# Two groups of scratch stores of an input projection, begun on the sync engine's queue instead of the scalar engine's

## The chip, the cores and the metric

One Trainium2 chip, one core. The metric is the device time of one execution in microseconds (us), the median of several runs. TensorE (PE in the profile) multiplies, VectorE (DVE), ScalarE (ACT) and GpSimd (POOL) work elementwise, SyncE (SP) only begins DMA transfers. SP and ACT each begin DMAs on a queue of their own (SPq, ACTq).

## What is computed

An encoder layer over 3,072 tokens (2,048 of a sample, 1,024 of a prompt), all in float32: a modulation, an input projection, two sequence mixers, an output projection with a layer norm, a mixture of 16 experts, and a second layer norm. The part that matters here:

```python
proj = h @ w_in[i]
z, xbc, dt_raw, u = jnp.split(proj, [...])
y_ssd = _ssd_mixer(z, xbc, dt_raw, ...)      # depthwise conv + chunked scan
y_s5 = _s5_mixer(u, lam_re, lam_im, log_step, b_re, b_im, c_re, c_im, ...)
...
    lam_bar = jnp.exp(lam * step)            # in _s5_mixer, for each direction
    b_bar = ((lam_bar - 1.0) / lam)[..., None] * b_in
    bu = jnp.einsum('blgi,gpi->blgp', ugc, b_bar)
    _, states = lax.associative_scan(_diag_recurrence, (lam_bar..., bu), axis=1, reverse=reverse)
    y = y + jnp.real(jnp.einsum('blgp,gip->blgi', states, c_out))
```

The second mixer (`_s5_mixer`) needs tables that hang on its parameters alone: powers of `lam_bar` times `b_bar` and `c_out`. They are worked out for 16 pairs of channel groups, beside the input projection, and put into scratch memory in HBM.

## The kernel before

The function `project` does the projection in six stretches `m` = 0 to 5 of 512 tokens (m = 0 to 3 is the sample, 4 and 5 the prompt). Each stretch is 20 tiles on TensorE (`tile`, L569): eight of 512 columns for the convolution's channels (index `c`), then four groups `a` of 128 tokens with three tiles each: two halves of z (264 columns) and one of u (512 columns). Tiles go round a ring of four PSUM banks, which ScalarE empties (`take`, L653). After each group TensorE transposes rows (`turn_rows`, L576) and ScalarE copies them out (`take_rows`, L664). At the end of a sequence (m = 3 and m = 5, `ends`) comes a fifth, two-row `turn_rows`/`take_rows`. VectorE does the convolution of the first eight tiles and scales the next stretch's input.

Beside it the tables of the 16 pairs are made, one pair `p` at a time, from m = 2 on:

- GpSimd, `prepare(p)` (L512), 22 instructions in three thirds, all written into single buffers: the weights `pre` (128x512 operations, the first 6), the end `e` (128x544, the next 6), the turn rows `turn` (128x256 and smaller, the last 10). The first third waits until TensorE has transposed the weights of pair p-1 (`w_turned`), the second until the kernel products of p-1 are done and e of p-1 is stored (`e_stored`, L534), the last until the turn rows of p-1 are stored (`turn_stored`, L541).
- TensorE, `turn_weights(p)` (L586, matmuls on L594), waits for the first third; `kernel_of(p)` (L597, matmuls on L605) waits for the second.
- ScalarE, `take_weights(p)` (L673) and `take_kernel(p)` (L696), empties both and begins the stores.

Where this happens in a stretch is laid down by `hooks`: `turn_weights` of a stretch's four pairs stands after c = 1, after c = 5, after group a = 0 and after group a = 2 (`turn_at`), and `kernel_of` one tile further, which comes to after c = 2, after c = 6, after group a = 1 and after group a = 3 (`kernel_at`). The four are called hook 0 to 3 below. On hooks 2 and 3 three whole tiles lie between the two, and the last instruction before a hook's `kernel_of` is then a u tile.

In the kernel before, ScalarE begins all stores of the tables: `store_turn(p - 1)` right after `take_weights(p)`, so at `turn_at[p]`; `store_e(p)` at the start of `take_kernel(p)`, ahead of its own four copies (L704). Each of the two is four DMAs. SyncE's program (L442 to L473) begins the projection's own transfers in a fixed order: for each m the input of m+1 (L449), the store of bc (L454), and for each group z (L458), u (L460) and the rows xb (L464), each behind a wait for the engine that makes it. ScalarE and SyncE both end with waits for their stores; then comes the next block (`decays`, L752).

Of the kernel before, what the change touches and what calls it, by code (L numbers as in the profile page):

```python
# [38 lines left out]
CT = CONV_CH // P  # L39
# [7 lines left out]
G5, CH5, N5 = 32, 16, 64  # L47
PAIRS = G5 // 2
T5 = 16
C_S, C_P = SAMPLE // T5, PROMPT // T5  # L50
C_ALL = C_S + C_P
# [343 lines left out]
def project(nc, C, S, x_t, conv_w, conv_b, zs, bc, xb, u, tables, w_pack, e_pack, turn_pack, kernels):  # L395
# [11 lines left out]
    with ExitStack() as ctx:  # L407
# [12 lines left out]
        pre, e, turn, t1, t2, wt, lags, unbroken = (work[:, at[n]:at[n + 1]] for n in range(len(sizes)))  # L420
# [5 lines left out]
        pads, prepared, w_turned, w_taken, kernel_mm, lags_taken = (  # L426
            S(n) for n in ("pads", "prepared", "w_turned", "w_taken", "kernel_mm", "lags_taken"))
        w_stored, lags_stored = S("w_stored"), S("lags_stored")
        e_stored, turn_stored = S("e_stored"), S("turn_stored")
        PREP = 22  # L430
        hooks = [(m, after) for m in range(2, NWIDE) for after in (1, 5, CT + 2, CT + 8)]
        assert len(hooks) == PAIRS
        turn_at, kernel_at = ({(m, after + n): p for p, (m, after) in enumerate(hooks)} for n in (0, 1))
# [6 lines left out]
        with nc.Block() as block:  # L440
            @block.sync
            def _(sp):  # L442
                sp.dma_start(cw[:], conv_w).then_inc(conv_here, 16)
                sp.dma_start(cb[:], conv_b).then_inc(conv_here, 16)
                load_tables(sp)
                for m in range(NWIDE):
                    if 1 <= m < NWIDE - 1:
                        sp.wait_ge(product, m * TILES)
                        sp.dma_start(C.x_t[:, (m + 1) % 2], x_t[m + 1]).then_inc(C.x_here[(m + 1) % 2], 16)  # L449
                    lo = HALO if m in starts else 0  # L450
                    hi = SPAN if m in ends else WIDE
                    at = m * WIDE - HALO
                    sp.wait_ge(activated, (m + 1) * CT)
                    sp.dma_start(bc[:, :, at + lo:at + hi].rearrange("c p n -> p c n"), out[:, SSD // P:CT, lo:hi]).then_inc(bc_stored, 16)  # L454
                    for a in range(TPW):
                        n = m * TPW + a
                        sp.wait_ge(emptied, m * TILES + CT + 3 * a + 2)
                        sp.dma_start(zs[n * P:(n + 1) * P, :], z_out[:, n % 2, :]).then_inc(z_stored[n % 2], 16)  # L458
                        sp.wait_ge(emptied, m * TILES + CT + 3 * a + 3)
                        sp.dma_start(u[n * P:(n + 1) * P, :], u_out[:, n % 2, :]).then_inc(u_stored[n % 2], 16)  # L460
                        b = blocks_before(m) + a
                        skip = lo if a == 0 else 0
                        sp.wait_ge(rows_ready, b + 1)
                        sp.dma_start(xb[at + a * P + skip:at + (a + 1) * P, :], rows[skip:P, b % 2, :]).then_inc(rows_stored[b % 2], 16)  # L464
                    if m in ends:
                        b = blocks_before(m) + TPW
                        sp.wait_ge(rows_ready, b + 1)
                        sp.dma_start(xb[at + WIDE:at + SPAN, :], rows[0:HALO, b % 2, :]).then_inc(rows_stored[b % 2], 16)
                sp.wait_ge(bc_stored, NWIDE * 16)
                for j in range(2):  # L470
                    sp.wait_ge(z_stored[j], NT // 2 * 16)
                    sp.wait_ge(u_stored[j], NT // 2 * 16)
                    sp.wait_ge(rows_stored[j], uses(blocks_before(NWIDE), j) * 16)  # L473
# [178 lines left out]
            def _(act):  # L652
# [11 lines left out]
                def take_rows(m, a):  # L664
                    b = blocks_before(m) + a
                    n = min(P, SPAN - a * P)
                    act.wait_ge(turned, b + 1)
                    if b >= 2:
                        act.wait_ge(rows_stored[b % 2], b // 2 * 16)
                    act.activation(rows[0:n, b % 2, 0:4 * P], turned_to[0][0:n, :], ACT.Copy)  # L670
                    act.activation(rows[0:n, b % 2, 4 * P:XB * P], turned_to[1][0:n, 0:(XB - 4) * P], ACT.Copy).then_inc(rows_ready, 1)

                def take_weights(p):  # L673
                    act.wait_ge(w_turned, p + 1)
                    act.wait_ge(w_stored, p * 16)
                    act.wait_ge(lags_stored, p * 32)
                    for r in range(2):
                        act.activation(wt[:, r * 4 * P:(r + 1) * 4 * P], prep_bank[r][:, :], ACT.Copy).then_inc(w_taken, 1)
                    act.wait_ge(w_taken, (p + 1) * 2)
                    act.dma_start(w_pack[p], wt).then_inc(w_stored, 16)  # L680

                def store_e(p):
                    by = e.rearrange("p (d r n) -> p d r n", r=2, d=2)
                    for g in range(2):
                        for d in range(2):
                            act.dma_start(e_pack[p, d, :, :, g], by[g * N5:(g + 1) * N5, d, :, d * CH5:d * CH5 + T5 * CH5]).then_inc(e_stored, 16)

                def store_turn(p):
                    act.wait_ge(prepared, (p + 1) * PREP)
                    by = turn.rearrange("p (d a c) -> p d a c", a=3, d=2)  # L690
                    for g in range(2):
                        for d in range(2):
                            lo = C_P * (1 - d)
                            act.dma_start(turn_pack[p, d, :, :, g], by[g * N5:(g + 1) * N5, d, :, lo:lo + C_ALL + 2]).then_inc(turn_stored, 16)

                def take_kernel(p):  # L696
                    act.wait_ge(kernel_mm, p + 1)
                    store_e(p)
                    n = LAGS * CH5
                    parts = ((slice(0, CH5), slice(0, SELF)), (slice(AHEAD, AHEAD + CH5), slice(SELF, n)))  # L700
                    by_group = lags.rearrange("i (g n) -> i g n", g=2)
                    for g in range(2):
                        for strip, cols in parts:
                            act.activation(by_group[strip, g, cols], prep_bank[g][strip, cols], ACT.Copy).then_inc(lags_taken, 1)  # L704
                    act.wait_ge(lags_taken, (p + 1) * 4)
                    for strip, cols in parts:
                        act.dma_start(kernels[p].rearrange("g i n -> i g n")[:, :, cols], by_group[strip, :, cols]).then_inc(lags_stored, 16)

                def beside(m, n):
                    if (m, n) in turn_at:  # L710
                        take_weights(turn_at[m, n])
                        if turn_at[m, n]:
                            store_turn(turn_at[m, n] - 1)
                    if (m, n) in kernel_at:
                        take_kernel(kernel_at[m, n])

# [2 lines left out]
                for m in range(NWIDE):  # L719
# [7 lines left out]
                    for a in range(TPW):  # L727
                        n, r = m * TILES + CT + 3 * a, m * TPW + a
# [12 lines left out]
                        take_rows(m, a)  # L741
                    if m in ends:
                        take_rows(m, TPW)
                store_turn(PAIRS - 1)
                act.wait_ge(w_stored, PAIRS * 16)
                act.wait_ge(lags_stored, PAIRS * 32)
                act.wait_ge(e_stored, PAIRS * 64)
                act.wait_ge(turn_stored, PAIRS * 64)
    S.clear()

# [1685 lines left out]
```

## Time and profile before

| | us |
|---|---|
| median of 3 runs (lowest, highest) | 3451.01 (3445.44, 3454.47) |
| the profiled execution: its own time | 3446.31 |
| the profiled execution: its span | 3444.5 |
| PE busy | 3055.4 (89%) |
| DVE, ACT, POOL busy | 1359.4, 656.8, 1128.6 |
| the projection, about 60 to 777 us of the span: PE busy | 703.95 of 717.00 |

The span is from the first to the last instruction; the execution's own time has 1.8 us around it. Times of single instructions below are from the span's start.
### The profile page before, as it was taken

The numbers are of one execution on the slowest core, as the hardware profiler recorded it, in microseconds if no ns is written. First come the engines' busy times: TensorE is split into PE (matmuls) and PEld (weight loads), VectorE is DVE, ScalarE is ACT, GpSimd is POOL, SyncE is SP. The second block draws the span as 40 slices with busy tenths as digits, with TensorE's granted clock in tenths as the row PEclk, the third lists the DMA queues.
The fourth block names the chain that finished last, engine by engine and source line by source line (L and its number), as shares of the span: only waits on it lengthen the run. The fifth ranks groups of instructions, "written<-read, shape, count | busy, mean of one in ns | idle before, by whom it ended". The sixth has DMA issues, their size and how long they took to land. (4 is left out here: it accounts for less than half of the span.)

```text
span 3444.5 us, 33772 instructions
## 1 busy us (share of the span) xinstructions
PE 3055.4 (89%) x10120; PEld 1608.6 (47%) x10121; DVE 1359.4 (39%) x1919; ACT 656.8 (19%) x1362; POOL 1128.6 (33%) x1139
## 2 busy tenths in 40 slices
PE   7999999996788686799999379999999999999990
PEld 3555555552466464355555244444444444444440
DVE  2845236313688795233333532222222222222226
ACT  1112222221466311111111001111111111111106
POOL 0024676652577300122222122222222222222216
PEclk9999999997888798899999689999999999999995
DMA  6212333237633496522221054454444455442218
GB/s 256 80 45 87 121 110 101 84 115 309 164 105 108 107 222 166 221 94 98 98 98 46 34 189 122 131 161 122 126 142 124 127 153 168 122 122 49 49 37 311
DMA packets 147617, 440.91 MB, mean 128 GB/s; under 512 B 18953, under 2 KB 64265, under 8 KB 138561
## 3 DMA queue, kind: packets, MB, share of 16 engines
q1 hardware_dynamic: 79192, 285.40, 24.4%
q0 software_dynamic: 21168, 66.08, 8.8%
q10 hardware_dynamic: 47162, 88.21, 7.5%
q8 instruction: 54, 0.88, 0.1%
q14 instruction: 41, 0.34, 0.0%
HBM read 300.59 MB, written 139.03 MB: 128 GB/s over the span
## 5 line engine op out<-in xcount | busy, mean ns | idle before, releaser
L2073 PE MATMUL bank<-wg,exp_ht 128*128 x1008 | 456.0, 595 | 15.5 <-DVE exp_ht L2156 15.5
L2091 PE MATMUL bank<-wd,exp_hid_t 128*128 x1008 | 444.6, 594 | 0.9 <-ACT exp_hid_t L2127 0.9
L2073 PE MATMUL bank<-wu,exp_ht 128*128 x1008 | 442.9, 592 | 0.0
L2177 DVE TENSOR_TENSOR exp_out<-bank,exp_gates 128x512 f32<-128x512 f32 x126 | 81.2, 686 | 779.9 <-PE bank L2091 779.9
L2032 POOL DMA_INDIRECT x<-exp_out,exp_rows x63 | 102.6, 1629 | 871.6 <-DVE exp_out L2177 827.6
L1615 PE MATMUL bank<-mix_wo,mix_yt 128*128 128x512 f32 x768 | 341.2, 598 | 21.2 <-issue 13.7
L573 PE MATMUL bank<-x_t,w_in 128*128 128x512 f32 x768 | 338.7, 600 | 6.1 <-DMA w_in<-in_w_in 6.1
L573 PE MATMUL bank<-w_in,x_t 128*128 128x264 f32 (+1 forms) x1152 | 339.6, 455 | 0.0
L2091 PEld LDWEIGHTS bank<-wd,exp_hid_t 128*128 128x128 f32 x1008 | 192.0, 191 | 242.8 <-issue 242.8
L2073 PEld LDWEIGHTS bank<-wu,exp_ht 128*128 128x128 f32 x1008 | 191.5, 190 | 241.1 <-issue 241.1
L2073 PEld LDWEIGHTS bank<-wg,exp_ht 128*128 128x128 f32 x1008 | 188.4, 192 | 228.3 <-issue 228.3
L2020 POOL DMA_INDIRECT exp_h<-h,exp_index x252 | 243.9, 968 | 107.1 <-issue 60.7
L573 PEld LDWEIGHTS bank<-w_in,x_t 128*128 128x128 f32 x1152 | 217.5, 190 | 108.2 <-issue 83.2
L1615 PEld LDWEIGHTS bank<-mix_wo,mix_yt 128*128 128x128 f32 x768 | 143.1, 191 | 189.4 <-issue 177.8
L573 PEld LDWEIGHTS bank<-x_t,w_in 128*128 128x128 f32 x768 | 145.9, 192 | 182.5 <-issue 176.0
L2127 ACT ACTIVATE exp_hid_t<-bank 128x512 f32<-128x512 f32 x63 | 37.6, 597 | 999.1 <-PE bank L2081 951.1
L499 DVE SCALAR_TENSOR_TENSOR pro_acc<-pro_raw,pro_cw,pro_acc 128x514 f32<-128x514 f32 x192 | 200.2, 1043 | 6.8
L497 DVE TENSOR_SCALAR pro_acc<-pro_raw,pro_cw 128x514 f32<-128x514 f32 x48 | 35.7, 743 | 319.5 <-ACT pro_raw L655 319.4
L2163 DVE TENSOR_TENSOR exp_hid<-exp_silu,bank 128x512 f32<-128x512 f32 x63 | 43.3, 687 | 283.2 <-PE bank L2073 283.2
L514 POOL TENSOR_TENSOR pro_work<-pro_work 128x512 f32<-128x512 f32 (+2 forms) x96 | 117.5, 1224 | 7.5
L1558 DVE TENSOR_TENSOR mix_v<-bank,mix_g 128x512 f32<-128x512 f32 x24 | 16.6, 692 | 234.8 <-PE bank L1615 234.8
L1521 POOL TENSOR_SCALAR mix_mean<-mix_mean 128x1 f32<-128x1 f32 x24 | 5.3, 220 | 291.4 <-DVE mix_mean L1567 291.4
(358 smaller groups left out, 3741.1 us busy)
## 6 DMA issues: line engine op xcount, KB each, us to landing
wg<-in_w_gate SPq DMA_DIRECT2D x16, 2048.0 KB, 8.1
wu<-in_w_up SPq DMA_DIRECT2D x16, 2048.0 KB, 9.0
wd<-in_w_down SPq DMA_DIRECT2D x16, 2048.0 KB
x_t<-in_x_t SPq DMA_DIRECT2D x6, 2048.0 KB, 8.7
mix_xt<-in_x SPq DMA_DIRECT2D x6, 2048.0 KB
x<-mix_v ACTq DMA_DIRECT2D x24, 512.0 KB
h<-mix_h ACTq DMA_DIRECT2D x24, 512.0 KB, 2.6
com_v<-x SPq DMA_DIRECT2D x24, 512.0 KB, 7.0
```

Of the source, the lines that this page charges most:

```text
L497: steps.then(dve.tensor_scalar(to, raw[:, c, 0:SPAN], cw[:, c, 0:1], None, ALU.mult))
L499: steps.then(dve.scalar_tensor_tensor(out=to, in0=raw[:, c, k:k + SPAN], scalar=cw[:, c, k:k + 1], in1=to, op0=ALU.mult, op1=ALU.add))
L514: tt = lambda o, a, b, op: steps.then(pool.tensor_tensor(o, a, b, op))
L573: mul = pe.matmul(bank[n % RING][:, 0:cols], left(k), right(k), start=k == 0, stop=k == KT - 1)
L1615: mul = pe.matmul(C.bank[2 + 2 * (a % 2) + q][:, :], yt[:, j, k, a * P:(a + 1) * P], wo[:, k, q * WIDE:(q + 1) * WIDE], start=k == 0, stop ...
L2020: pool.indirect_dma_start(out=h[:, j, g, :], out_offset=None, in_=h_quads, in_offset=bass.IndirectOffsetOnAxis(ap=index[:, j, g:g + 1], ax ...
L2032: pool.indirect_dma_start(out=y_dram, out_offset=bass.IndirectOffsetOnAxis(ap=rows[:, j:j + 1], axis=0), in_=out[:, j, :], in_offset=None, ...
L2073: mul = pe.matmul(bank[:, :], ht[:, j, k, :], flat(of[:, bass.ds(e % 2, 1), k * DE:(k + 1) * DE]), start=k == 0, stop=k == KT - 1)
L2091: mul = pe.matmul(bank[:, :], hid_t[:, j, k, :], flat(wd[:, bass.ds(e % 2, 1), k * D + q * WIDE:k * D + (q + 1) * WIDE]), start=k == 0, st ...
L2127: act.activation(hid_t[:, j].rearrange("p k n -> p (k n)"), hid_b[:, :], ACT.Copy).then_inc(hid_taken, 1)
L2163: dve.tensor_tensor(hid[:], silu[:], up_b[:, :], ALU.mult).then_inc(hid_done, 1)
L2177: dve.tensor_tensor(out[:, j, q * WIDE:(q + 1) * WIDE], bank[:, :], gates[:, j, q * WIDE:(q + 1) * WIDE], ALU.mult).then_inc(out_read, 1)
```

## The change

`store_turn` and `store_e` move from ScalarE's program into SyncE's. A helper `store_tables(m, n)` is called from SyncE's loop and does, at `kernel_at[p]`, first `store_turn(p - 1)` and then `store_e(p)`; on the first eight tiles the calls stand ahead of the store of bc, on the groups between the store of u and that of the rows. `store_turn` waits for `prepared`, `store_e` now waits for `kernel_mm` itself. The last `store_turn` and the waits for both stay at the end, on SyncE. The DMAs and their sizes are the same.

```diff
+                def store_turn(p):
+                    sp.wait_ge(prepared, (p + 1) * PREP)
+                    by = turn.rearrange("p (d a c) -> p d a c", a=3, d=2)
+                    for g in range(2):
+                        for d in range(2):
+                            lo = C_P * (1 - d)
+                            sp.dma_start(turn_pack[p, d, :, :, g], by[g * N5:(g + 1) * N5, d, :, lo:lo + C_ALL + 2]).then_inc(turn_stored, 16)
+
+                def store_e(p):
+                    sp.wait_ge(kernel_mm, p + 1)
...
+                            sp.dma_start(e_pack[p, d, :, :, g], ...).then_inc(e_stored, 16)
+
+                def store_tables(m, n):
+                    if (m, n) in kernel_at:
+                        p = kernel_at[m, n]
+                        if p:
+                            store_turn(p - 1)
+                        store_e(p)
+
                 for m in range(NWIDE):
...
                     at = m * WIDE - HALO
+                    for c in range(CT):
+                        store_tables(m, c)
                     sp.wait_ge(activated, (m + 1) * CT)
...
                         sp.dma_start(u[n * P:(n + 1) * P, :], u_out[:, n % 2, :]).then_inc(u_stored[n % 2], 16)
+                        for q in range(3):
+                            store_tables(m, CT + 3 * a + q)
...
+                store_turn(PAIRS - 1)
+                sp.wait_ge(e_stored, PAIRS * 64)
+                sp.wait_ge(turn_stored, PAIRS * 64)
...
                 def take_kernel(p):
                     act.wait_ge(kernel_mm, p + 1)
-                    store_e(p)
...
                     if (m, n) in turn_at:
                         take_weights(turn_at[m, n])
-                        if turn_at[m, n]:
-                            store_turn(turn_at[m, n] - 1)
...
-                store_turn(PAIRS - 1)
                 act.wait_ge(w_stored, PAIRS * 16)
                 act.wait_ge(lags_stored, PAIRS * 32)
-                act.wait_ge(e_stored, PAIRS * 64)
-                act.wait_ge(turn_stored, PAIRS * 64)
```

## Rows read from the trace of the kernel before

**Rows 1.** The page: the span.
```profile
span 3444.5 us, 33772 instructions
```

**Rows 2.** Busy time by stretch (m = 3): PE, PEld, DVE, ACT, POOL, clock, DMA, GB/s.
```profile
397.00:521.00 124.00, 118.75 (x482) 67.66 (x481) 54.71 (x56) 29.51 (x66) 86.64 (x90) 0.99 0.36 114
```

**Rows 3.** Waits from 270 to 782 us: total, times, longest.
```profile
POOL pro_work L519 <- DMA turn_pack<-pro_work: 139.8, 15, 19.9
...
PE bank L583 <- ACT pro_rows L671: 10.5, 2, 5.3
```

**Rows 4.** Timeline of PE: turn_weights is L594, kernel_of is L605.
```profile
389.02 1.14 PE L605 MATMUL bank<-pro_work,pro_b_bar 64*16 64x256 f32 x24
404.69 1.04 PE L594 MATMUL bank<-ident,pro_work 128*128 128x128 f32 x8
412.52 1.14 PE L605 MATMUL bank<-pro_work,pro_b_bar 64*16 64x256 f32 x24
...
480.06 1.14 PE L605 MATMUL bank<-pro_work,pro_b_bar 64*16 64x256 f32 x24
495.98 1.04 PE L594 MATMUL bank<-ident,pro_work 128*128 128x128 f32 x8
511.59 1.14 PE L605 MATMUL bank<-pro_work,pro_b_bar 64*16 64x256 f32 x24
536.22 1.04 PE L594 MATMUL bank<-ident,pro_work 128*128 128x128 f32 x8
...
643.11 1.14 PE L605 MATMUL bank<-pro_work,pro_b_bar 64*16 64x256 f32 x24
658.78 1.04 PE L594 MATMUL bank<-ident,pro_work 128*128 128x128 f32 x8
...
765.68 1.14 PE L605 MATMUL bank<-pro_work,pro_b_bar 64*16 64x256 f32 x24
```

**Rows 5.** Timeline of ACT's and SP's queues in the second half of m = 3.
```profile
467.01 2.74 ACTq L694 DMA_DIRECT2D turn_pack<-pro_work  x4
...
480.85 0.33 SPq L460 DMA_DIRECT2D u<-pro_u_out  x1
...
498.17 0.34 ACTq L680 DMA_DIRECT2D w_pack<-pro_work  x1
...
512.92 2.49 ACTq L686 DMA_DIRECT2D e_pack<-pro_work  x4
```

**Rows 6.** Timeline of POOL, VectorE idle: turn rows of pair 6, weights of pair 7.
```profile
472.32 0.62 POOL L519 TENSOR_TENSOR pro_work<-pro_turn_coarse,pro_turn_fine 128x256 f32<-128x256 f32 x1 [4.81 <-DMA turn_pack<-pro_work]
...
477.99 1.06 POOL L519 TENSOR_TENSOR pro_work<-pro_power_w,pro_b_bar 128x512 f32<-128x512 f32 x1
...
483.63 1.27 POOL L514 TENSOR_TENSOR pro_work<-pro_work 128x512 f32<-128x512 f32 x1
```

**Rows 7.** Timeline of POOL beside VectorE's convolution: pairs 4 (turn rows) and 5.
```profile
414.27 0.81 POOL L519 TENSOR_TENSOR pro_work<-pro_turn_coarse,pro_turn_fine 128x256 f32<-128x256 f32 x1 [11.63 <-DMA turn_pack<-pro_work]
...
421.25 1.06 POOL L519 TENSOR_TENSOR pro_work<-pro_power_w,pro_b_bar 128x512 f32<-128x512 f32 x1
...
429.88 1.18 POOL L519 TENSOR_TENSOR pro_work<-pro_c,pro_power_y 128x544 f32<-128x544 f32 x1
...
437.44 1.40 POOL L514 TENSOR_TENSOR pro_work<-pro_work 128x544 f32<-128x544 f32 x1
```

**Rows 8.** Timeline at the end of m = 3.
```profile
515.45 1.54 ACT L704 ACTIVATE pro_work<-bank 16x256 f32<-16x256 f32 x4 [3.10 <-issue]
...
518.93 1.44 PE L583 MATMUL bank<-ident,pro_out 128*2 128x128 f32 x6 [5.25 <-ACT pro_rows L671]
```

**Rows 9.** Busy time by stretch, columns as in rows 2; clock behind the count of POOL.
```profile
518.00:521.00 3.00, 2.07 (x7) 1.16 (x8) 0.00 (x0) 1.38 (x4) 2.91 (x3) 0.50 0.39 146
521.00:525.00 4.00, 4.00 (x6) 1.66 (x5) 0.00 (x0) 0.25 (x1) 3.51 (x3) 0.52 0.63 178
525.00:529.00 4.00, 4.00 (x11) 1.79 (x10) 0.00 (x0) 0.00 (x0) 0.00 (x0) 1.00 0.81 348
...
836.00:840.00 4.00, 2.08 (x6) 1.02 (x4) 0.00 (x0) 0.60 (x1) 1.04 (x1) 0.86 0.98 395
```

**Rows 10.** Timeline of the queues at the end of the projection.
```profile
775.06 1.99 ACTq L694 DMA_DIRECT2D turn_pack<-pro_work  x3
...
782.26 0.34 SPq L768 DMA_DIRECT2D dec_bias<-in_ssd_dt_bias  x1
```

More of the change, by code:

```diff
@@ L445, in _ @@
                 load_tables(sp)
+                def store_turn(p):
[7 more added lines that the diff above has]
+                    sp.wait_ge(kernel_mm, p + 1)
+                    by = e.rearrange("p (d r n) -> p d r n", r=2, d=2)
+                    for g in range(2):
+                        for d in range(2):
+                            sp.dma_start(e_pack[p, d, :, :, g], by[g * N5:(g + 1) * N5, d, :, d * CH5:d * CH5 + T5 * CH5]).then_inc(e_stored, 16)
+                def store_tables(m, n):
[4 more added lines that the diff above has]
+                        store_e(p)
                 for m in range(NWIDE):
@@ L680, in take_weights @@
                     act.dma_start(w_pack[p], wt).then_inc(w_stored, 16)
[L682 to L694, printed above, removed]
                 def take_kernel(p):
                     act.wait_ge(kernel_mm, p + 1)
-                    store_e(p)
                     n = LAGS * CH5
```

## The prediction, made before the changed kernel was run

> **What bounds the kernel now.** I read the page first for the span [rows 1]; its own execution took 3446.3 us, 4.7 below the median of the three runs. The change touches only the projection, so I took the busy time by stretch next: in m = 3 TensorE is busy 118.75 of 124 us [rows 2], and the waits say where the rest is: one wait of 5.3 us, for ScalarE's copy of the rows, at each of the two sequence ends [rows 3]. Everywhere else in the stage TensorE runs without a gap. So whatever ScalarE, GpSimd or SyncE do counts only where TensorE comes to wait for them. GpSimd waits much, 139.8 us in 15 waits, all for the store of the previous pair's turn rows [rows 3]. That wait is harmless as long as its next first third, which `turn_weights` waits for, is done in time. The question is how far it is from that, hook by hook, and this the timeline tells.
>
> **What the change removes.** ScalarE loses 128 DMA beginnings: 2.74 us for the four of a turn store, 2.49 for the four of an e store [rows 5]. Nobody waits for ScalarE but at the sequence ends, so 14 of 16 pairs give nothing. At the end of m = 3 ScalarE stood 3.10 us before its copies on L704, because the e store's beginnings (2.49) lay ahead [rows 5, 8]; the row copy and the fifth `turn_rows` follow in a chain. Without them TensorE's wait falls from 5.25 to about 2.8: **-2.5 us**. At the end of m = 5 TensorE's work no longer matters, only the last stores (below).
>
> The clock: during the 5.25 us wait the granted clock fell to 0.50 and stayed there to about 525 us [rows 9]. TensorE worked in it from 518.93 to about 524.9, so 3.0 us of its work were lost. With a wait of 2.8 I expect it mostly not to fall: up to **-3.0 us**.
>
> **What the change moves.** The e stores start at the same point, right after `kernel_mm`, and cost little. The turn stores are the point. The store of pair p-1 was begun at `turn_at[p]`; now SyncE, whose program runs strictly in order, begins it at `kernel_at[p]`. On hooks 0 and 1 it comes no later than before: nothing of SyncE's stands in the way between `kernel_at[p-1]` and `kernel_at[p]`, and it waits just for `prepared`. On hooks 2 and 3 it stands behind the stores of z and u of the group before: the turn rows of pair 5 were begun at 467.01 [rows 5] and can now be begun only behind the u store, which starts 0.79 us after the L605 matmuls of pair 6 (480.85 against 480.06) and takes 0.33 [rows 4, 5].
>
> The chain from a hook's `kernel_of`, called k: u store begun, k+1.12; four beginnings, +2.75 (I take ACT's price, because a 128-row transfer costs 0.34 on ACT's queue and 0.33 on SP's [rows 5]); landing, 2.57 (from 469.75, when the last was begun, to GpSimd's start at 472.32 [rows 5, 6]); so GpSimd starts the turn rows at k+6.4. They take 5.7 (472.32 to 477.99), and the weights of the next pair 6.9 (477.99 to 484.90) [rows 6]. They are ready at **k+19.1**. When does TensorE want them?
>
> Hook 2 to hook 3, within a stretch: 495.98 - 480.06 = 15.9 us after k [rows 4]. TensorE waits 19.1 - 15.9 = 3.1 us, in each of m = 2 to 5: **+12.6**. The wait doesn't heal later: the next chain starts from the next k, which is shifted too.
>
> Hook 3 to hook 0 of the next stretch, m = 2 to 3 and m = 4 to 5: 404.69 - 389.02 and 658.78 - 643.11, both 15.67 [rows 4]. Here VectorE's convolution begins about 10 us after k, and GpSimd's pieces become slower beside it: turn rows 7.0 (414.27 to 421.25), weights 8.6 (421.25 to 429.88), e 9.0 (to 438.84) [rows 7]. Uncontended they would be ready at 19.1, fully contended at k+22.1. The chain lies half in it: I take 20.4, a wait of 4.7, and another 0.6 at `kernel_of`, which comes 7.83 us after (404.69 to 412.52 [rows 4]) while the e third takes 7.8 to 9.0. **+10.6** for the two (bounds 3.4 and 7.4 each, so 7 to 15).
>
> Hook 3 to hook 0 at the sequence end, m = 3 to 4: before, 536.22 - 511.59 = 24.6 [rows 4], less the 5.5 gained above is 19.1, just what the chain needs, and a little more beside VectorE. So some of the gain is taken back: I book **-4.5** for this place together (bounds -2.5, if the clock falls anyway, and -5.5).
>
> The end of the stage: the last pair's turn rows now wait for the store of pair 14, which stands behind the last u store. k is 765.68 [rows 4]; 6.4 + 5.7 + 2.75 for the last store's beginnings ends at k+14.9. Before, the last beginning ended at 777.05 [rows 10], k+11.4, and the next block started 5.2 us later [rows 10]. **+3.5**.
>
> Sum without the clock: 12.6 + 10.6 - 4.5 + 3.5 = 22.2.
>
> **The clock in the new waits.** A wait of 5.25 cost 3.0 of work [rows 8, 9]. The two of about 4.7 should cost the same, less the 0.6 each that the slower tiles then hide: +4.8. For 3.1 the trace has no like: there are pauses shorter than that with a lowered clock (0.86 over 836 to 840, with PE busy 2.08 of 4 us [rows 9]), but in a thin stretch, not amid solid work. Between 0 and 3.0 I take half: 4 x 1.5 = +6. Together 22.2 + 4.8 + 6 = 33: 3446.3 + 33 = 3479 for an execution like the profiled one, 3484 beside the median; I say 3483.
>
> On the clock the Trainium skill (TensorE: Matmul & The Clock Gate, section "HAM oscillation") says that waits between bursts of matmuls let the next burst start at half rate each time. Its single wait here agrees with the 5.25 us one. By that rule read strictly all six waits would pay, which is the third rival.
>
> What I cost at nothing: SyncE's own transfers behind the new stores. Rows xb of a hook's group come behind 0.33 + 2.75 + 2.49 of beginnings from 480.85 on, so at 486.4, and ScalarE's copy was ready only around 487; if that cover went, ScalarE would have a whole group (16 us) before it needs the buffer again. The turn store of hook 3's pair comes behind the 2 MB input load on the same queue, but GpSimd wants it only after its e third, 8 us or more later. A landing 1.4 longer, as pair 3's (410.3 to 414.27 [rows 7]), would add 1.4 to each of the seven chains.
>
> **Rivals.** *(1) Not slower: the beginnings were all that mattered.* GpSimd's wait for the turn store is the longest of the stage, and on hooks 0 and 1 it ends sooner now. If SyncE reached the stores of hooks 2 and 3 some 5 us earlier than I read, TensorE would never wait, and there would remain -2.5, -3.0 and about 2.5 at the end: 3443 beside the median. For it: GpSimd has 11.1 us to spare at hook 3 (484.90 against 495.98 [rows 4, 6]). Against: the start moves by 14.2 (472.32 to k+6.4). It decides from a start at k+3.3. The Trainium skill (DMA: Bandwidth & Descriptors, section "Issuing engines are not separate DMA queues") says that beginning DMAs on another engine only saves that sequencer's time. That rule alone gives this rival's 3443, since it leaves out what the order on the new queue does.
>
> *(2) Beginning on SyncE is much cheaper* (0.33 each, as plain stores, in place of 0.69): each chain is 1.4 shorter, waits of 1.7 x 4 and about 3.5 x 2, the end +0.7, no lowered clock at the short ones: 6.8 + 7 - 4.5 + 0.7 + 6 = 16, so 3467.
>
> *(3) The clock falls at all six waits and at the sequence end*: 22.2 + 4.8 + 12 + 2 = 41, 3492; with the long landings besides some 50, 3501.
>
> **Chances.** The forecast 0.60, rival 2 0.13, rival 3 0.14, rival 1 0.09, anything else 0.04. No change and 0.3% (10.4 us) can about be told apart here. Slower by over 0.3% is the forecast, rival 3 and nearly all of rival 2: 0.87; within 0.3% rival 1 and a bit of rival 2: 0.10; faster by over 0.3% would need more than all of TensorE's waits and the clock give back: 0.03. The range goes from a little under rival 2, 3463, to rival 3 with long landings, 3503.
>
> **What would show it.** Right: PE rows on L594 with idle before them that GpSimd's L514 ended, about 3 us at pairs 3, 7, 11, 15 and 4 to 6 us at pairs 4 and 12, none at the other pairs; GpSimd's turn rows of pairs 2, 3, 6, 7, 10, 11, 14, 15 starting about 6.4 us after L605, the others without a wait for a store; L583 at the end of m = 3 waiting under 3 us; the block after the projection about 30 us later than 782.3. Wrong: L594 without waits (rival 1); turn stores begun in 1.4 us instead of 2.75 (rival 2); clock at 0.50 after each wait (rival 3).

## The result and the profile after

The changed kernel takes 3485.46 us (median of 4 runs, 3481.71 to 3487.23), the kernel before beside it 3450.51 (3445.44 to 3454.47): 35 us more, a ratio of 1.0101 with a 95% interval of 1.0083 to 1.0118. Forecast were 3483 and a range of 3463 to 3503. The profiled execution took 3484.99 us, its span is 3483.2.

The waits of the stage, 270 to 830 us, in the columns of [rows 3]. In the new numbering L624 is `turn_weights`' transpose, L635 `kernel_of`, L613 `turn_rows`, L549 and L544 are GpSimd's products and sums, L453 is `store_turn` and L460 `store_e`, both on SyncE now.

```profile
POOL pro_work L549 <- DMA turn_pack<-pro_work: 172.2, 8, 29.8
PE bank L624 <- POOL pro_work L544: 24.6, 6, 5.8
PE bank L613 <- ACT pro_rows L701: 5.5, 2, 2.8
```

The second line is new: TensorE waits six times for GpSimd, 24.6 us in all. GpSimd waits for the turn store 8 times instead of 15 (the pairs behind hooks 2 and 3), but longer. The number of its waits fell and their harm grew. The two waits at the sequence ends went from 10.5 to 5.5 us [rows 3].

TensorE's timeline says where the six are (answers to [rows 4]):

```profile
365.60 1.14 PE L635 MATMUL bank<-pro_work,pro_b_bar 64*16 64x256 f32 x24
384.33 1.09 PE L624 MATMUL bank<-ident,pro_work 128*128 128x128 f32 x8 [2.65 <-POOL pro_work L544]
399.99 1.14 PE L635 MATMUL bank<-pro_work,pro_b_bar 64*16 64x256 f32 x24
421.60 1.97 PE L624 MATMUL bank<-ident,pro_work 128*128 128x128 f32 x8 [5.79 <-POOL pro_work L544]
432.18 1.14 PE L635 MATMUL bank<-pro_work,pro_b_bar 64*16 64x256 f32 x24
...
499.71 1.14 PE L635 MATMUL bank<-pro_work,pro_b_bar 64*16 64x256 f32 x24
518.46 1.27 PE L624 MATMUL bank<-ident,pro_work 128*128 128x128 f32 x8 [2.67 <-POOL pro_work L544]
535.80 1.14 PE L635 MATMUL bank<-pro_work,pro_b_bar 64*16 64x256 f32 x24
540.68 1.44 PE L613 MATMUL bank<-ident,pro_out 128*2 128x128 f32 x6 [2.78 <-ACT pro_rows L701]
...
653.82 1.97 PE L624 MATMUL bank<-ident,pro_work 128*128 128x128 f32 x8 [4.42 <-POOL pro_work L544]
...
693.66 1.97 PE L624 MATMUL bank<-ident,pro_work 128*128 128x128 f32 x8 [5.74 <-POOL pro_work L544]
...
790.02 1.97 PE L624 MATMUL bank<-ident,pro_work 128*128 128x128 f32 x8 [3.36 <-POOL pro_work L544]
```

They are pairs 3, 4, 7, 11, 12 and 15. At the other ten pairs this wait is missing.

The chain behind one of them, that of pair 7, on SyncE's queue and on GpSimd:

```profile
500.50 0.33 SPq L485 DMA_DIRECT2D u<-pro_u_out  x1
500.87 2.50 SPq L453 DMA_DIRECT2D turn_pack<-pro_work  x4
503.41 2.56 SPq L460 DMA_DIRECT2D e_pack<-pro_work  x4
506.02 0.59 SPq L491 DMA_DIRECT2D xb<-pro_rows  x1
```

```profile
505.83 0.62 POOL L549 TENSOR_TENSOR pro_work<-pro_turn_coarse,pro_turn_fine 128x256 f32<-128x256 f32 x1 [26.06 <-DMA turn_pack<-pro_work]
...
511.50 1.06 POOL L549 TENSOR_TENSOR pro_work<-pro_power_w,pro_b_bar 128x512 f32<-128x512 f32 x1
...
517.15 1.26 POOL L544 TENSOR_TENSOR pro_work<-pro_work 128x512 f32<-128x512 f32 x1
```

From `kernel_of` at 499.71: the turn store begins 1.16 us after it, right behind the u store; GpSimd starts the turn rows at +6.1, the next weights at +11.8, and ends them at 518.41, +18.7. TensorE would have been there 2.67 us sooner. Before, the same store began at 467.01, ahead of that `kernel_of` [rows 5].

The clock at the waits (stretch, PE, PEld, DVE, ACT, POOL, then the granted clock, as in [rows 9]):

```profile
382.00:390.00 8.00, 5.67 (x33) 5.09 (x34) 0.00 (x0) 2.60 (x6) 7.68 (x7) 1.00 0.37 146
421.00:427.00 6.00, 5.40 (x13) 3.33 (x14) 2.65 (x3) 1.08 (x2) 5.76 (x5) 0.50 0.21 87
518.00:522.00 4.00, 3.54 (x17) 3.32 (x18) 0.00 (x0) 1.75 (x4) 3.84 (x4) 0.66 0.08 33
540.00:546.00 6.00, 5.32 (x11) 2.49 (x12) 0.00 (x0) 1.38 (x4) 3.87 (x7) 0.50 0.92 257
653.00:659.00 6.00, 5.18 (x19) 4.73 (x20) 0.00 (x0) 1.96 (x4) 5.76 (x6) 0.50 0.20 84
694.00:697.00 3.00, 3.00 (x11) 2.16 (x10) 1.64 (x2) 1.08 (x2) 2.92 (x3) 0.54 0.00 0
790.00:796.00 6.00, 5.98 (x22) 5.34 (x23) 0.00 (x0) 1.96 (x4) 5.73 (x6) 0.52 0.33 133
```

After five of the six waits, and after the 2.78 us one at the end of m = 3, the clock is lowered: 0.50 to 0.66 in these stretches, where a value between 0.50 and 1.00 is the mean of a stretch that lay at both levels. After the wait of pair 3 (2.65 us) it stayed at 1.00.

The end of the projection, in time against [rows 10]:

```profile
820.18 2.50 SPq L453 DMA_DIRECT2D turn_pack<-pro_work  x4
827.61 0.37 SPq L778 DMA_DIRECT2D dec_bias<-in_ssd_dt_bias  x1
```

To compare the stages I count from the first `kernel_of` (289.96 before, 298.06 after) to the first row of the next block: 492.3 us before, 529.6 after, **+37.3**. By place, from one `kernel_of` to the next:

| place | before | after | more | forecast, clock included |
|---|---|---|---|---|
| hook 2 to 3, m = 2, 3, 4, 5 | 31.5 each | 34.4, 36.1, 38.8, 37.9 | 21.0 | 18.6 |
| hook 3 to 0, m = 2 to 3 and 4 to 5 | 23.5 each | 32.2, 30.9 | 16.1 | 15.4 |
| the same at the sequence end, m = 3 to 4 | 32.5 | 30.0 | -2.5 | -4.5 |
| last `kernel_of` to the next block | 16.6 | 19.2 | 2.6 | 3.5 |

### The profile page after: what moved, and what is told of

It reads as the page before. It is cut to its first block and busy times, and to the rows that moved or that the text cites. A ratio compares the mean times of both kernels' runs of the same rounds, so it can differ in the third digit from the quotient of the medians.

```text
span 3483.2 us, 33772 instructions
## 1 busy us (share of the span) xinstructions
PE 3073.2 (88%) x10120; PEld 1616.9 (46%) x10121; DVE 1371.1 (39%) x1919; ACT 658.2 (19%) x1362; POOL 1146.2 (33%) x1139
## 5 line engine op out<-in xcount | busy, mean ns | idle before, releaser
L529 DVE SCALAR_TENSOR_TENSOR pro_acc<-pro_raw,pro_cw,pro_acc 128x514 f32<-128x514 f32 x192 | 221.4, 1153 | 6.8
L544 POOL TENSOR_TENSOR pro_work<-pro_work 128x512 f32<-128x512 f32 (+2 forms) x96 | 118.6, 1236 | 7.5
L1568 DVE TENSOR_TENSOR mix_v<-bank,mix_g 128x512 f32<-128x512 f32 x24 | 16.6, 692 | 234.6 <-PE bank L1625 234.6
```

The source lines that it names most:

```text
L529: steps.then(dve.scalar_tensor_tensor(out=to, in0=raw[:, c, k:k + SPAN], scalar=cw[:, c, k:k + 1], in1=to, op0=ALU.mult, op1=ALU.add))
L544: tt = lambda o, a, b, op: steps.then(pool.tensor_tensor(o, a, b, op))
```

## The experiments

Theory A was that of the prediction: the single `turn` buffer ties GpSimd to the moment at which its store begins, and on hooks 2 and 3 the order of SyncE's program puts that moment behind a u store. Rival B: the sync queue itself is dearer. Rival C: the e stores carry a part. Two further kernels try whether something faster comes of it. All runs are measured beside the kernel before on the same chip; the stage is counted as above.

| kernel | median us | ratio to before, 95% interval | stage us | against 492.3 |
|---|---|---|---|---|
| changed kernel | 3485.46 | 1.0101 (1.0083 to 1.0118) | 529.6 | +37.3 |
| e1: turn store at its old place, on SP | 3445.08 | 0.9987 (0.9975 to 0.9999) | 487.6 | -4.7 |
| e2: only the e stores moved | 3439.26 | 0.9975 (0.9962 to 0.9988) | 486.3 | -6.0 |
| e3: only the turn stores moved | 3508.67 | 1.0182 (1.0163 to 1.0200) | 550.0 | +57.7 |
| e4: turn store late, but on ACT | 3490.52 | 1.0130 (1.0112 to 1.0149) | 531.4 | +39.1 |
| e6: turn store between z and u | 3442.42 | 0.9980 (0.9970 to 0.9989) | 487.2 | -5.1 |
| e8: turn store behind the e store | 3534.06 | 1.0252 (1.0231 to 1.0272) | 580.3 | +88.0 |
| e7: e1, rows first at sequence ends | 3438.43 | 0.9970 (0.9958 to 0.9982) | 482.8 | -9.5 |
| e9: e2, rows first at sequence ends | 3436.58 | 0.9962 (0.9951 to 0.9973) | 481.7 | -10.6 |

The kernel before had a median of 3449.87 beside e1 to e4 and of 3450.58 beside the others.

**e1, the turn store back at its place in the order, still on SyncE.**

```diff
-                        p = kernel_at[m, n]
-                        if p:
-                            store_turn(p - 1)
-                        store_e(p)
+                    if (m, n) in turn_at and turn_at[m, n]:
+                        store_turn(turn_at[m, n] - 1)
+                    if (m, n) in kernel_at:
+                        store_e(kernel_at[m, n])
```

> Both groups of stores stay on the sync queue, but the turn store of pair p-1 is begun at turn_at[p], where the scalar engine began it before. Theory A (the cost is the late start of the turn store on hooks 2 and 3, behind a u store of a later group): no wait of TensorE on the weights transposes (L624 or its new number) over 0.5 us at any pair; the projection ends some 3 to 6 us earlier than in the kernel before; time 3442 to 3450. Rival B (the sync queue itself is dearer: transfers behind its 2 MB input load, or slower beginnings): waits stay, time 3470 or more.

Measured: 3445.08, and in the stage's list of waits no wait of TensorE's matmuls on GpSimd is left; of the two waits for rows there remains

```profile
PE bank L612 <- ACT pro_rows L700: 5.8, 2, 2.9
```

The same 128 stores on the same queue cost nothing in this order. Rival B, as the cause of the loss, falls.

**e4, the reverse: the late place, but on ScalarE's queue.**

```diff
                     if (m, n) in turn_at:
                         take_weights(turn_at[m, n])
-                        if turn_at[m, n]:
-                            store_turn(turn_at[m, n] - 1)
                     if (m, n) in kernel_at:
+                        if kernel_at[m, n]:
+                            store_turn(kernel_at[m, n] - 1)
                         take_kernel(kernel_at[m, n])
```

> Nothing moves to the sync queue. The scalar engine begins the turn store of pair p-1 at kernel_at[p] instead of turn_at[p], ahead of take_kernel. Theory A (the place in order counts, not the queue): the same six waits of TensorE, the chain starts 1.2 us after L605 as on the sync queue, time 3480 to 3495 (2.7 us more at the sequence end, since the copies stand behind 5.2 us of beginnings). Rival B (the sync queue counts): 3450 to 3465.

Measured: 3490.52, within what A expected, and the six waits at the same pairs:

```profile
PE bank L594 <- POOL pro_work L514: 25.0, 6, 7.0
PE bank L583 <- ACT pro_rows L671: 15.1, 2, 7.6
```

25.0 us on six waits, against 24.6 in the changed kernel. With e1 this makes a square of two places and two queues: the place moves the stage by 42.0 us on SyncE's queue and 39.1 on ScalarE's, the queue moves it by 4.7 at the early place and 1.8 at the late one.

**e2 and e3, each group of stores moved alone.** e2 keeps `store_turn` on ScalarE at `turn_at`, e3 keeps `store_e` on ScalarE at the start of `take_kernel`.

> Only the e stores move to the sync queue; the turn stores stay on the scalar engine where they were. Theory A: no slowdown, 3443 to 3451, TensorE's wait at the end of m = 3 falls from 5.25 to about 2.8 us. Rival C (the e stores' place on the sync queue holds up GpSimd's e third or the projection's own stores): 3455 or more.

> Only the turn stores move to the sync queue, at kernel_at[p]; the e stores stay on the scalar engine. Theory A: all of the slowdown and the 2.5 us of the sequence end not won: 3485 to 3490, TensorE's waits on the transposes at pairs 3, 4, 7, 11, 12, 15 as in the changed kernel. Rival C (the e stores carry a good part): under 3475.

e2 measured 3439.26, under its range, with no wait of TensorE on GpSimd beyond 0.8 us in the stage, and 2.90 us instead of 5.25 at the end of m = 3; the stage is 6.0 us shorter, and the other 4.6 us of the difference in medians lie outside it and I can't place them. Rival C falls: the e stores are the half of the change that helps.

e3 was worse than expected, 3508.67 against at most 3490. Its trace shows where the time went. Both engines begin their stores in the same moment, SyncE's and ScalarE's queue of e3:

```profile
358.67 3.58 SPq L453 DMA_DIRECT2D turn_pack<-pro_work  x4
```

```profile
358.84 3.46 ACTq L707 DMA_DIRECT2D e_pack<-pro_work  x4
```

GpSimd and TensorE in e3:

```profile
366.17 0.62 POOL L540 TENSOR_TENSOR pro_work<-pro_turn_coarse,pro_turn_fine 128x256 f32<-128x256 f32 x1 [32.17 <-DMA turn_pack<-pro_work]
```

```profile
357.51 1.14 PE L626 MATMUL bank<-pro_work,pro_b_bar 64*16 64x256 f32 x24
...
378.80 1.97 PE L615 MATMUL bank<-ident,pro_work 128*128 128x128 f32 x8 [5.21 <-POOL pro_work L535]
```

Four beginnings take 3.58 instead of 2.50, and from the last to GpSimd's start pass 3.92 us instead of 2.46. The turn rows start at k+8.7 instead of k+6.1; over the six chains the start is 1.2 to 2.6 us later than in the changed kernel. The waits are 5.21, 8.59, 5.27, 5.66, 8.60 and 5.11 us, and the clock falls at all six. These six places make 14.5 of the 20.5 us by which the stage is longer than the changed kernel's; 3.4 lie at the sequence end (2.5 were expected) and 2.6 at the end of the stage. So there is a cost of queues after all, and it goes with two engines beginning small-row stores at once: at all eight such places of e3 SyncE's four take 3.54 us or more and ScalarE's 3.44 or more, while six of the eight in the changed kernel take 2.50 to 2.52. That the overlap causes it is inferred from this coincidence; no run tests it alone, and single groups of four take 3 us or more now and then with nothing beside them (3.26 us at 412.97 in the changed kernel).

**e6, the turn store one transfer sooner.** On hooks 2 and 3 it stands between the z and the u store, everything else as in the changed kernel.

```diff
-                        if p:
+                        if p and n < CT:
                             store_turn(p - 1)
                         store_e(p)
...
                         sp.dma_start(zs[...], z_out[...]).then_inc(z_stored[n % 2], 16)
+                        for q in range(3):
+                            if (m, CT + 3 * a + q) in kernel_at:
+                                store_turn(kernel_at[m, CT + 3 * a + q] - 1)
                         sp.wait_ge(emptied, m * TILES + CT + 3 * a + 3)
                         sp.dma_start(u[...], u_out[...]).then_inc(u_stored[n % 2], 16)
```

> As the changed kernel, but on hooks 2 and 3 the turn store stands on the sync queue between the z and the u store of its group, one transfer earlier (7.1 us earlier in the trace of before: 473.8 against 480.85). Theory A (only the start of the turn store counts, and each chain is 2.7 to 6 us too late): GpSimd starts the turn rows 7 us sooner, all waits of TensorE on the transposes under 0.5 us, time 3440 to 3450. Rival B (the sync queue is busy and the waits are spread): some waits of 2 us or more stay, 3460 or more.

Measured: 3442.42, no such wait of TensorE's matmuls. GpSimd starts pair 6's turn rows at 478.26, 1.2 us before `kernel_of` (479.44), and on all eight hooks 2 and 3 it starts before `kernel_of`. One line moved past one other transfer is the whole difference between 35 us lost and a few won.

**e8, the dose the other way: behind the e store.** `store_e(p)` and `store_turn(p - 1)` are swapped.

> As the changed kernel with the two stores swapped: e first, turn behind it, so that the turn store is begun 2.55 us later on each hook. Theory A: each of the six chains grows by 2.55 us and the end by up to 2.5; waits on the transposes about 5.2 us (pairs 3, 7, 11, 15) and 8.3 us (pairs 4, 12); with the clock falling at more of them 18 to 24 us over the changed kernel, 3503 to 3510. A rival in which the waits do not come from the start of this store: no more than 3 us over the changed kernel.

Measured: 3534.06, 49 us over the changed kernel where 18 to 24 were expected, and far outside the stated range. The six waits came about as forecast or up to 1.6 us longer (5.51, 5.51, 6.79 and 6.49 at pairs 3, 7, 11, 15; 9.32 and 8.83 at pairs 4 and 12), but in all there are

```profile
PE bank L624 <- POOL pro_work L544: 60.6, 14, 9.3
```

14 waits, and not six. I had left out a second effect of my own edit: behind `store_e` the turn store also inherits its wait for `kernel_mm`, on hooks 0 and 1 too, where it had been free to go as soon as `prepared` allowed. At pair 5, for example, it begins at 437.54, behind the e store that follows `kernel_of` at 433.69, and TensorE waits 2.48 us. The steps from hook 0 to 1 and from hook 1 to 2 grew by 27.0 us in all, the lowered clock included, out of the 50.8 us by which the stage is longer than the changed kernel's. That is the mechanism of this case once more, on hooks that the change had left alone.

**e7 and e9, can the gain be had without the loss?** Both take ScalarE's row copy of the last group ahead of its kernel products at the two sequence ends; e7 on top of e1, e9 on top of e2.

```diff
+                        if m in ends and a == TPW - 1:
+                            take_rows(m, a)
                         for q in range(3):
                             beside(m, CT + 3 * a + q)
-                        take_rows(m, a)
+                        if not (m in ends and a == TPW - 1):
+                            take_rows(m, a)
```

> As e1 (turn store at its old place, both on the sync queue), and at the two sequence ends the scalar engine copies the rows of group 3 ahead of the kernel products of that hook. TensorE's wait at the end of m = 3 falls from 2.9 to about 1.3 us, and the clock should not fall there: 2 to 4 us under e1, 3440 to 3446.

> As e2 (only the e stores on the sync queue), with the same rows-first order at the sequence ends. The same gain at the end of m = 3: 2 to 4 us under e2, 3434 to 3441, the fastest of all if e2's lead over e1 is real.

The timeline of TensorE and the stretches behind it in e9:

```profile
513.86 0.81 PE L600 MATMUL bank<-ident,pro_out 128*2 128x128 f32 x6 [1.05 <-ACT pro_rows L688]
```

```profile
514.00:518.00 4.00, 4.00 (x15) 1.99 (x14) 0.00 (x0) 1.92 (x5) 2.65 (x3) 1.00 0.75 210
518.00:522.00 4.00, 4.00 (x11) 1.85 (x10) 0.00 (x0) 0.36 (x1) 3.84 (x4) 1.00 0.93 295
```

The wait is 1.05 us instead of 5.25 [rows 8], and the clock stays at 1.00. With 2.9 us, in e1 and e2, it had still fallen for a short stretch (0.60 over 519 to 523 in e1). The stage is 4.8 us shorter in e7 than in e1, and 4.5 shorter in e9 than in e2. e7's median of 3438.43 is 6.7 us under e1's and below its stated range; the stage accounts for 4.8 of them. e9 fell into its range. e9 takes 3436.58 us, 0.38% under the kernel before. e7, 0.30% under it, can't be told from e9; the intervals overlap.

## Why the prediction was right

- **Where it counts: only TensorE's waits.** Right. GpSimd's wait for turn stores grew from 139.8 to 172.2 us, and this alone says nothing: in e1 it fell to 112.4 and in e2 to 133.7, and the time followed TensorE's waits in all of them.
- **The moved turn store.** Right, and the cause is shown: e1, e6 and e4 change place and queue apart. The chain came out at k+18.7 (forecast 19.1), the wait at 2.65 and 2.67 us (3.1).
- **Hook 2 to 3.** Forecast 12.6 and 6 for the clock, measured 21.0: 13.1 of waits and 7.9 beyond them. The waits of m = 2 and m = 3 were shorter than forecast, those of m = 4 and m = 5 longer, so their sum came out closer than its terms: in m = 4 the four beginnings took 4.30 us in place of 2.75, so the wait was 4.42, and in m = 5 they took 2.95, with 3.36; what slowed them stays open. That variation I had in the range, not in the sum.
- **Hook 3 to 0.** Forecast 15.4, measured 16.1. The weights were ready at k+21.5, nearer the fully contended end (22.1) than my 20.4; the waits were 5.8 and 5.7, not 4.7, and the 0.6 booked at `kernel_of` did not come. Beyond the waits the two places lost 2.9 and 1.7 us, 4.6 against 4.8 forecast: one of the two was low for a shorter time.
- **The sequence end.** ScalarE's part was right (5.25 to 2.78, forecast 2.8). The clock was the term that failed: I expected it "mostly not to fall" after so short a wait. It fell, and the gain was 2.5 instead of 4.5.
- **The end of the stage.** 2.6 for 3.5.
- **The clock in general.** Half at 3.1 us, nearly all at 4.7 was the assumption. Measured: none after one wait of 2.65, a lowered clock after 2.67, 3.36, 4.42, 5.74 and 5.79. This term came near by luck: in e4 the clock fell at only three of the six waits. It stayed at 1.00 after waits of 2.68, 2.90 and 3.83 us there, and in e8 it fell after one of 2.00, so the length of the wait, on which I had built the term, does not settle it. The Trainium skill (TensorE: Matmul & The Clock Gate, section "HAM oscillation") has each such wait pay; the changed kernel's trace agrees in five of six, that of e4 in three of six.
- **SyncE's own transfers cost nothing.** Right: ScalarE has no wait for a store in the list of waits.
- **The sum.** 33 forecast, 37.3 in the stage, 35 in the medians. The two traces' spans differ by 38.7: the changed kernel's first `kernel_of` is 8.1 us late, before any changed instruction runs, and 6.6 us are gone again after the stage. Neither belongs to the change as far as the code says. The closeness of 3485 to 3483 is in part such luck.
- **Rival 1** named k+3.3 as the point from which it decides. e6 put the start before it, at k-1.2, and landed at 3442, where rival 1 had 3443. **Rival 2** fell (2.50 us for four beginnings on SP, 2.75 on ACT). **Rival 3** was right about five of six waits, yet the lowered stretches were partly short, and the price stayed under its 41.

## What to carry to other kernels

Moving a store to a queue that is idle also moves it in the order of that queue's program, and if its buffer is single, the producer runs at the pace of the new place. So read what stands ahead of it there, find the first instruction that needs the buffer again, and compare with the slack of the engine that sets the time, hook by hook: here 11 us of slack met a delay of 14. Split such an edit: the half that took beginnings out of ScalarE's chain (e2) won 0.25%, the other half lost more than 1%.

## What the runs showed that I had not expected

- Where two engines begin small-row stores at the same moment, both take longer: 3.58 and 3.46 us for four beginnings instead of 2.50 and 2.49, and 1.5 us more until GpSimd starts (e3, first such place). The cause is not tested alone.
- The length of a wait amid solid work does not tell whether the clock falls, between 2.0 and 3.8 us. In the changed kernel it fell after 2.67 and not after 2.65. In e8 it fell after waits of 2.00, 2.31, 2.47, 2.48 and 2.51 us and stayed after one of 2.21; in e4 it stayed after 2.68, 2.90 and 3.83 and fell after 2.72. A wait of 1.05 us left it alone (e7, e9). The longest wait that left the clock alone (e4) and the shortest that lowered it (e8), each with the stretch behind it:

```profile
790.36 1.09 PE L594 MATMUL bank<-ident,pro_work 128*128 128x128 f32 x8 [3.83 <-POOL pro_work L514]
```

```profile
790.00:796.00 6.00, 5.64 (x33) 5.06 (x34) 0.00 (x0) 2.19 (x5) 5.76 (x6) 1.00 0.38 153
```

```profile
571.71 1.92 PE L624 MATMUL bank<-ident,pro_work 128*128 128x128 f32 x8 [2.00 <-POOL pro_work L544]
```

```profile
571.00:575.00 4.00, 3.29 (x10) 2.39 (x11) 3.93 (x4) 1.38 (x3) 3.84 (x4) 0.60 0.00 0
```

- The executions differ before the stage begins. The same 16 matmuls of the modulation took 1.92 us in the trace of before (17.85 us) and 3.64 in that of after (18.37 us). Over the whole modulation this adds up: the projection's first matmul starts at 39.08 before and at 47.18 after, which is the 8.1 us of late start. The granted clock reads 1.00 over 16 to 24 us in the trace of after, so the profile does not show what made them slower:

```profile
17.85 1.92 PE L374 MATMUL bank<-mod_wt,cond 128*32 128x512 f32 x16 [0.35 <-DMA mod_wt<-in_w_mod]
```

```profile
18.37 3.64 PE L374 MATMUL bank<-mod_wt,cond 128*32 128x512 f32 x16
```
